# A hybrid encoder layer on eight cores: the second norm as a stream of its own, and the last tile's end in two halves of 256 tokens

## The chip, the cores and the metric

The kernel runs on the eight cores of one Trainium2 chip, one batch element of 4096 tokens on each core; the cores exchange nothing. The metric is the device time of the slowest core in microseconds. Engines: PE is TensorE (PEld its weight loads), DVE is VectorE, ACT is ScalarE, POOL is GpSimd, and SP's queue issues most of the DMA.

## The reference, cut to what matters

One layer, with the residual scaled by ALPHA; all of it is computed for x of 4096 by 1024 on each core. The change touches the last two lines.

```python
h = x @ w_in[l]                    # 1024 -> 8192, split into u, v, q, f, i, og, g_a, g_b
y_a = sgu_mixer(gelu(u), gelu(v), ...)
y_b = hgrn2_mixer(q, f_pre, i_in, og, ...)
merged = sigmoid(g_a) * (y_a @ w_branch[l, 0]) + sigmoid(g_b) * (y_b @ w_branch[l, 1])
x = layer_norm(ALPHA * x + merged @ w_out[l], ln1_g[l], ln1_b[l])
ffn = conv_ffn(x, ffn_w_up[l], ffn_conv_w[l], ffn_conv_b[l], ffn_w_down[l])   # 1024 -> 2*2816 -> 1024
ple = sigmoid(x @ ple_w_gate[l]) * (p[l] @ ple_w_proj[l])
x = layer_norm(ALPHA * x + ffn + ple, ln2_g[l], ln2_b[l])
```

## The kernel before

Everything is transposed: channels lie on the 128 partitions, tokens on the free axis. A core works through NT = 8 tiles of TT = 512 tokens. A 1024-channel quantity is KC = 8 blocks `dj` of 128x512, and almost every matmul is 128x128 weights against 512 token columns (`block`, L538, 8 of them to a block).

Each engine's program is made of a few generators, each yielding once per instruction or per group of matmuls: `f` is the front (input projection, spatial gating, recurrence, merge), `g` the front of tile 1, `o` the output projection and first norm, `b` the back (gate and value projections L538, convolution, per-layer embedding L726, down projection L737, second norm L560, L912 to L944, L984, L1315 to L1225). `weave` runs them in the order of a string in `TURNS`: "f10 g6" means ten steps of `f`, then six of `g`. There is such a string for every engine, SP's DMA order included, and one for PSUM banks ("bank"). So each engine's order is fixed when the program is written; every dependence is a wait on a counting semaphore, and each queue is in order. On PE the back of tile t is woven with the front of tile t+2; the last tile's back has nothing to be woven with.

The down projection of a tile: for each pair `dp` of output blocks, three weight pieces (8, 8 and 6 of the 22 hidden chunks) are multiplied, 176 matmuls in all. `dve_back` adds each finished bank to the residual (L1315), and `dve_sums` adds up the block (L1199, L1202) and its square (L1207), which ACT computes (L912, L918) into a buffer of the ring AC, the six `tb` buffers that the convolution uses as well. Then `act_ln` casts both sums to bf16 (L927, L930), `pe_ln` adds them over the partitions with a matmul by a constant matrix each (L560), ACT and DVE make the inverse deviation (L937, L1216, L941, L944), DVE subtracts the mean from eight blocks (L1220) and multiplies eight (L1225), ACT scales and shifts them (L984, "fin"), and SP stores each two of them to HBM (`sp_out`, L1484, 512 KB).

All of that is inside the streams `b`: on PE the norm's two matmuls are the last step of the tile's back, on ACT and DVE the norm stands between this tile's last step and the next tile's first.

Weights are read from HBM scratch into eight slots of 512 KB (`load`, L493). In steady state the front has five slots in turn and the back three; the last tile's back has all eight ("last"). SP waits until a slot's last reader is done, then issues. The residual buffer `resid` of tile t+2 is loaded from xT (`sp_resid`, L1459) once the result of tile t has left it, so this load waits on SP until the store has landed:

```python
else:
    S.wait_ge(*d_o[i].at(t - 2))
S.e.dma_start(out=part(ress[rown(t)], i), in_=xT[t, :, i * 1024:(i + 1) * 1024]).then_inc(*d_r[i].did(t))
```

All that SP has queued behind it waits too, weight loads included.

## Time and profile before

| | us |
|---|---|
| median of three runs | 2558.68 |
| lowest, highest | 2554.79, 2928.94 |
| the profiled execution, its own time | 2549.11 |
| its span on the slowest core (core 4), first to last instruction | 2547.6 |
| spans of the eight cores | 2502.2 to 2547.6 |

The profile is of the slowest core. Times of events are counted from the span's start; 1.5 us of the execution's time lie outside the span. The three runs hold one disturbed one, the highest. PE is the engine to watch: its idle time, and what ended it, tells where the span could be shorter. The trace of the other cores is there as well, in less detail here.

### The profile page before, as it was taken

The page shows a single profiled execution, that of the slowest core. Times are in us where ns is not written, and L with a number is a line of the kernel's source. Part 1 is how long each engine was busy: PE and PEld are TensorE (multiplying, and loading weights), DVE is VectorE, ACT ScalarE, POOL GpSimd, SP SyncE. Part 2 cuts the span into 40 slices and gives each one's busy share as a digit, 9 for nine tenths or more (in the row PEclk, how much of TensorE's full clock was granted, in tenths as well). Part 3 has the DMA queues.
Part 4 walks back from the last instruction along what each step waited for, and adds up shares of the span by engine and source line. Part 5 has one row for each costly group of instructions (what it writes and reads, how often), then busy time and mean ns, then how long its engine had stood idle before and what let it go on. Part 6 is the DMA issues. An engine that isn't in the chain of part 4 may idle for free.

```text
span 2547.6 us, 37651 instructions; the slowest of 8 cores (2502.2 to 2547.6 us)
## 1 busy us (share of the span) xinstructions
PE 2425.3 (95%) x12916; PEld 1237.3 (49%) x13154; DVE 1627.5 (64%) x2889; ACT 1423.2 (56%) x2411; POOL 177.8 (7%) x485
## 2 busy tenths in 40 slices
PE   6998999899999999999999999999999999999997
PEld 2556544354554445444554455544555454544443
DVE  2656539564766757475774857747576575857664
ACT  3876215564744758266672757627484475825452
POOL 2000001110000001000000000000000000100010
PEclk9977899899999999999999999999999999999998
...
GB/s 181 163 83 137 165 165 154 220 227 223 190 157 157 211 153 201 150 157 202 173 163 155 162 198 208 141 150 203 157 193 157 155 198 139 198 191 106 217 145 82
DMA packets 122727, 432.22 MB, mean 170 GB/s; under 512 B 13616, under 2 KB 13744, under 8 KB 122544
## 3 DMA queue, kind: packets, MB, share of 16 engines
...
q14 instruction: 70, 0.57, 0.1%
...
## 4 chain that ended last, share of the span: by engine, by line
PE 80%; DMA 12%; DVE 3%; ACT 3%; issue 1%; POOL 0%; SPq 0%; ACTq 0%; POOLq 0%; DVEq 0%
PE pg L538 57%; PE pg L737 11%; PE pg L650 4%; PE pg L582 3%; DMA outT<-sb_resid 2%; DMA sb_xbf<-xT 1%; DMA sb_wsl<-scr_v 1%; DMA scr_gt<-sb_wsl 1%; DMA sb_wsl<-w_dn 1%; PE pg L726 1%; DMA sb_wsl<-w_up 1%; DMA scr_dn<-sb_wsl 1%; DVE sb_resid L1220 1%; PE pg L701 1%; DMA scr_r<-sb_ft 1%
## 5 line engine op out<-in xcount | busy, mean ns | idle before, releaser
L538 PE MATMUL pg<-sb_xbf,sb_wsl 128*128 128x512 bf16 x6252 | 1441.1, 384 | 48.9 <-DMA sb_xbf<-xT 21.4
L538 PEld LDWEIGHTS pg<-sb_xbf,sb_wsl 128*128 128x128 bf16 x6400 | 627.0, 99 | 801.5 <-issue 116.5
L737 PE MATMUL pg<-sb_arena,sb_wsl 128*128 128x512 bf16 x1366 | 312.8, 380 | 4.6 <-DMA sb_wsl<-w_dn 2.4
L1178 DVE SCALAR_TENSOR_TENSOR sb_ta<-sb_ta,pg 128x512 f32<-128x512 f32 x112 | 76.9, 687 | 227.2 <-PE pg L538 227.2
L878 ACT ACTIVATE sb_ta<-pg 128x512 f32<-128x512 f32 x112 | 66.9, 598 | 273.0 <-PE pg L538 265.2
L737 PEld LDWEIGHTS pg<-sb_arena,sb_wsl 128*128 128x128 bf16 x1408 | 136.6, 98 | 160.3 <-issue 6.7
L1280 DVE SCALAR_TENSOR_TENSOR sb_tb<-sb_gs,sb_cst,sb_tb 128x512 f32<-128x512 f32 x176 | 131.7, 748 | 98.7 <-ACT sb_tb L966 86.5
L958 ACT ACTIVATE sb_gs<-pg 128x512 f32<-128x512 f32 x176 | 104.6, 594 | 135.3 <-PE pg L538 129.6
L1398 POOL COPY sb_cy<-sb_gs 128x2 f32<-128x2 f32 x176 | 55.7, 316 | 1529.0 <-ACT sb_gs L958 1526.7
L650 PE MATMUL pg<-sb_wsl,sb_xbf 128*128 128x256 bf16 x1024 | 127.5, 286 | 11.4 <-DMA sb_wsl<-scr_v 9.2
L966 ACT ACTIVATE sb_tb<-pg,sb_cst 128x512 f32<-128x512 f32 x176 | 136.4, 775 | 0.0
L1284 DVE SCALAR_TENSOR_TENSOR sb_tb<-sb_gs,sb_cst,sb_tb 128x512 f32<-128x512 f32 x176 | 131.6, 748 | 3.0
L1294 DVE TENSOR_TENSOR sb_arena<-pg,sb_tb 128x512 bf16<-128x512 f32 x176 | 114.5, 683 | 17.9 <-PE pg L538 12.9
L582 PE MATMUL pg<-sb_wsl,sb_xbf 128*128 128x256 bf16 x1024 | 123.7, 277 | 1.0 <-DMA sb_wsl<-w_in 1.0
L650 PEld LDWEIGHTS pg<-sb_wsl,sb_xbf 128*128 128x128 bf16 x1024 | 103.9, 102 | 34.9 <-issue 16.9
L971 ACT ACTIVATE sb_tb<-sb_tb 128x512 f32<-128x512 f32 x176 | 102.6, 629 | 25.8 <-DVE sb_tb L1284 25.0
L582 PEld LDWEIGHTS pg<-sb_wsl,sb_xbf 128*128 128x128 bf16 x1024 | 101.2, 99 | 23.9 <-issue 2.0
L538 PE MATMUL pg<-sb_yb,sb_wsl 128*128 128x512 bf16 x439 | 101.9, 379 | 0.5
L538 PE MATMUL pg<-sb_ya,sb_wsl 128*128 128x512 bf16 x435 | 100.1, 379 | 0.7
L1066 DVE SCALAR_TENSOR_TENSOR sb_hb<-sb_ft,pg 128x512 bf16<-128x512 f32 x56 | 38.4, 686 | 96.0 <-ACT sb_ft L801 96.0
L538 PE MATMUL pg<-sb_vn,sb_wsl 128*128 128x512 bf16 x436 | 98.0, 379 | 1.6 <-DVE sb_vn L1184 1.0
L1315 DVE TENSOR_TENSOR sb_resid<-sb_resid,pg 128x512 f32<-128x512 f32 x56 | 38.4, 685 | 76.7 <-PE pg L737 76.7
...
## 6 DMA issues: line engine op xcount, KB each, us to landing
sb_wsl<-scr_gt SPq DMA_DIRECT2D x77, 512.0 KB, 3.7
sb_wsl<-scr_vl SPq DMA_DIRECT2D x77, 512.0 KB, 3.9
sb_wsl<-scr_dn SPq DMA_DIRECT2D x56, 512.0 KB, 3.7
sb_wsl<-w_in POOLq DMA_DIRECT2D x31, 512.0 KB, 11.0
outT<-sb_resid SPq DMA_DIRECT2D x28, 512.0 KB, 7.6
sb_wsl<-scr_pg SPq DMA_DIRECT2D x28, 512.0 KB, 3.5
sb_resid<-xT SPq DMA_DIRECT2D x24, 512.0 KB, 9.0
sb_wsl<-scr_u SPq DMA_DIRECT2D x24, 512.0 KB, 4.4
```

Of the source, the lines that this page charges most:

```text
L538: m = P.e.matmul(out[:], lhsT=w[:, k * 256 + j * 128:k * 256 + (j + 1) * 128], rhs=rhs[:, k, :], start=(k == 0), stop=(k == KC - 1))
L582: m = P.e.matmul(out[:, ti * 256:(ti + 1) * 256], lhsT=xbf[:, k, b * 128:(b + 1) * 128], rhs=w[:, k * 256:(k + 1) * 256], start=(k == 0), ...
L650: m = P.e.matmul(out[:, c * 256:(c + 1) * 256], lhsT=xbf[:, k, b * 128:(b + 1) * 128], rhs=ws[c][:, k * 256:(k + 1) * 256], start=(k == 0) ...
L737: m = P.e.matmul(outs[s][:], lhsT=w[:, k * 256 + s * 128:k * 256 + (s + 1) * 128], rhs=arena[:, k0 + k, :], start=(k0 + k == 0), stop=(k0 ...
L878: A.go(e.activation(out=th, in_=PS.of(n, t, dj)[:], func=AF.Tanh, scale=0.5)).then_inc(*act_f.did(n, t, dj))
L958: A.go(e.activation(out=g_[:, 2:TT + 2], in_=PS.of("gt", t, c)[:], func=AF.Copy)).then_inc(*act_b.did("gs", t, c))
L966: A.go(e.activation(out=ac, in_=PS.of("gt", t, c)[:], func=AF.Identity, bias=cs("cb", c, 1), scale=cst[:, cw0 + 2:cw0 + 3])).then_inc(*act ...
L971: A.go(e.activation(out=AC.of("ac", t, c), in_=AC.of("ac", t, c), func=AF.Gelu_apprx_tanh)).then_inc(*act_b.did("ge", t, c))
L1178: V.go(e.scalar_tensor_tensor(out=th, in0=th, scalar=1.0, in1=PS.of(n, t, dj)[:], op0=ALU.add, op1=ALU.mult)).then_inc(*dve_f.did(n, t, dj))
L1280: V.go(e.scalar_tensor_tensor(out=ac, in0=g_[:, 1:TT + 1], scalar=cst[:, cw0 + 1:cw0 + 2], in1=ac, op0=ALU.mult, op1=ALU.add)).then_inc(*d ...
L1284: V.go(e.scalar_tensor_tensor(out=ac, in0=g_[:, 0:TT], scalar=cst[:, cw0:cw0 + 1], in1=ac, op0=ALU.mult, op1=ALU.add)).then_inc(*dve_b.did ...
L1294: V.go(e.tensor_tensor(out=arena[:, c, :], in0=PS.of("vl", t, c)[:], in1=AC.of("ac", t, c), op=ALU.mult)).then_inc(*dve_b.did("vl", t, c))
```

## The change

The second norm leaves `b` and becomes a stream `n` on PE, ACT and DVE with counters of its own (`pe_n`, `act_n`, `dve_n`). Its squares no longer go to the ring AC, but to the two `lnt` buffers, which the first norm uses as well. `halves(t)` gives one piece of 512 tokens for tiles 0 to 6 and two pieces of 256 for tile 7: its down projection, sums, norm and store are done for tokens 0 to 255 over blocks 0 to 7, and then for 256 to 511 over blocks 6, 7, 4, 5, 2, 3, 0, 1. The weights of pairs 3 and 2 are used for both pieces while they lie in their slots; those of pairs 1 and 0 are loaded again. All strings of `TURNS`, banks included, are new.

```diff
+        def halves(t):
+            if t < NT - 1:
+                return [((), slice(0, TT), tuple(range(KC)))]
+            return [((0,), slice(0, HT), tuple(range(KC))), ((1,), slice(HT, TT), (6, 7, 4, 5, 2, 3, 0, 1))]
...
+            if t == NT - 1:
+                for dp in (1, 0):
+                    for k0, nk in DN_K:
+                        out.append((("dn", t, dp, k0, 1), w_dn[dp][:, k0 * 256:(k0 + nk) * 256], nk * 256, [(pe_b, ("dk", t, dp, k0, 1))]))
...
-                for dp in range(4):
-                    outs = [bank(P, ("dn", t, 2 * dp + s), (dve_b, ("dn", t, 2 * dp + s))) for s in range(2)]
...
-                pe_ln(P, pe_b, act_b, dve_b, t, "l2")
-                yield
+                for tag, cols, order in halves(t):
+                    for dj in order[::2]:
+                        dp = dj // 2
...
+                                    m = P.e.matmul(outs[i][:, 0:cols.stop - cols.start], lhsT=w[:, k * 256 + i * 128:k * 256 + (i + 1) * 128],
+                                                   rhs=arena[:, k0 + k, cols], start=(k0 + k == 0), stop=(k0 + k == FC - 1))
...
+        def pe_norm2(P):
+            for t in range(NT):
+                for tag, cols, order in halves(t):
+                    pe_ln(P, pe_n, act_n, dve_n, t, "l2", tag, cols, order[-1])
+                    yield
...
+        def act_norm2(A):
+            e = A.e
+            for t in range(NT):
+                for tag, cols, order in halves(t):
+                    yield from act_sums(A, act_n, dve_n, dve_b, t, "l2", tag, cols, order)
+                    yield from act_ln(A, act_n, pe_n, dve_n, t, "l2", tag, cols, order[-1])
...
+        def dve_norm2(V):
+            for t in range(NT):
+                for tag, cols, order in halves(t):
+                    for dj in order:
+                        yield from dve_sums(V, dve_n, act_n, dve_b, t, dj, "l2", "dn", tag, cols, order)
+                    yield from dve_norm(V, dve_n, act_n, pe_n, t, "l2", tag, cols, order)
...
         def sp_out(S):
             for t in range(NT):
-                for i in range(4):
-                    S.wait_ge(*act_b.at("fin", t, 2 * i + 1))
-                    S.e.dma_start(out=outT[t, :, i * 1024:(i + 1) * 1024], in_=part(ress[bown(t)], i)
-                                  ).then_inc(*d_o[i].did(t))
-                    yield
+                for tag, cols, order in halves(t):
+                    for dj in order[::2]:
+                        i = dj // 2
+                        S.wait_ge(*act_n.at("fin", t, dj + 1, *tag))
+                        S.e.dma_start(out=outT[t, :, i * 1024:(i + 1) * 1024].rearrange("p (k t) -> p k t", t=TT)[:, :, cols],
+                                      in_=ress[bown(t)][:, 2 * i:2 * i + 2, cols]).then_inc(*d_o[i].did(t))
+                        yield
...
         "pe": (
-        "f1 b5 f3 b2 f2 b1 f2 b1 f8 b1 f2 b1 f1 b1 f1 b2 f4 b1 f2 b2 f2 b1 f7 b9 f1 b1 f2 b1 f1 b1 f2 b1 f2 b1 f5 b3 f1 "
-        "b1 f1 b3 f2 b1 f6 b5 f10 b7 f29 b1 f1 b2 o8 b5 o1 b105"),
+        "b5 f10 b5 f24 b1 f2 b1 f1 b1 f2 b1 f1 b2 o8 f4 o1 f1 b1 f2 b1 f1 b1 f2 b3 f3 b1 f3 b1 f12 b1 f1 b4 f1 b5 f1 b1 "
+        "b5 f10 b4 f22 b1 f2 b1 f2 b1 f1 b1 f2 b1 f1 b2 o8 b4 o1 b39 n1 b68 n1 b9 n1"),
```

First place: the queue of SP around the store of tile 2's result (outT), among the loads of weights: `scr_v` are the four weight pieces of the value projection v of tile 4, and `sb_resid<-xT` the residual of tile 4. Before:

```order
L493 DMA sb_wsl<-scr_vl 128x2048
L493 DMA sb_wsl<-scr_gt 128x2048
L1484 DMA outT<-sb_resid 128x1024
L493 DMA sb_wsl<-scr_gt 128x2048
L1484 DMA outT<-sb_resid 128x1024 x2
L493 DMA sb_wsl<-scr_vl 128x2048
L1459 DMA sb_resid<-xT 128x1024
L1484 DMA outT<-sb_resid 128x1024
L1459 DMA sb_resid<-xT 128x1024
L493 DMA sb_wsl<-scr_v 128x2048
L1459 DMA sb_resid<-xT 128x1024 x2
L493 DMA sb_wsl<-scr_v 128x2048
```

Now:

```order
L513 DMA sb_wsl<-scr_v 128x2048 x2
L513 DMA sb_wsl<-scr_vl 128x2048
L513 DMA sb_wsl<-scr_v 128x2048 x2
L513 DMA sb_wsl<-scr_vl 128x2048
L513 DMA sb_wsl<-scr_ga 128x2048
L513 DMA sb_wsl<-scr_gt 128x2048 x2
L1528 DMA outT<-sb_resid 128x1024
L513 DMA sb_wsl<-scr_vl 128x2048
L1501 DMA sb_resid<-xT 128x1024
L1528 DMA outT<-sb_resid 128x1024
L513 DMA sb_wsl<-scr_vl 128x2048
L1501 DMA sb_resid<-xT 128x1024
```

The last two of the four loads of `scr_v` stood behind loads of the residual and the store; now all four stand ahead of the first store, and the next front loads behind them are `ga`, `a`, `gb` and `bb`. The stores are no longer together.

Second place: PE at the end of tile 6's down projection (L737 before, L755 now). L560, now L576, are the norm's two matmuls, and the L538 (L558) behind them is tile 7's gate and value projections. Before:

```order
L538 MATMUL pg<-sb_xbf,sb_wsl 128x512 x8
L726 MATMUL pg<-sb_pbf,sb_wpp 128x512 x2
L538 MATMUL pg<-sb_xbf,sb_wsl 128x512 x8
L726 MATMUL pg<-sb_pbf,sb_wpp 128x512 x2
L737 MATMUL pg<-sb_arena,sb_wsl 128x512 x176
L560 MATMUL pg<-sb_tlo,sb_onesD 128x512 x2
L538 MATMUL pg<-sb_xbf,sb_wsl 128x512 x360
```

Now:

```order
L558 MATMUL pg<-sb_xbf,sb_wsl 128x512 x8
L742 MATMUL pg<-sb_pbf,sb_wpp 128x512 x2
L755 MATMUL pg<-sb_arena,sb_wsl 128x512 x176
L558 MATMUL pg<-sb_xbf,sb_wsl 128x512 x56
L576 MATMUL pg<-sb_tlo,sb_onesD 128x512 x2
L558 MATMUL pg<-sb_xbf,sb_wsl 128x512 x304
```

The norm's two matmuls are put behind 56 matmuls of tile 7's gate projection.

Third place: PE at the end of the program, tile 7's down projection and norm. Before:

```order
L726 MATMUL pg<-sb_pbf,sb_wpp 128x512 x2
L538 MATMUL pg<-sb_xbf,sb_wsl 128x512 x8
L726 MATMUL pg<-sb_pbf,sb_wpp 128x512 x2
L737 MATMUL pg<-sb_arena,sb_wsl 128x512 x176
L560 MATMUL pg<-sb_tlo,sb_onesD 128x512 x2
L292 UNCONDITIONAL_BRANCH
```

Now:

```order
L558 MATMUL pg<-sb_xbf,sb_wsl 128x512 x8
L742 MATMUL pg<-sb_pbf,sb_wpp 128x512 x2
L755 MATMUL pg<-sb_arena,sb_wsl 128x256 x220
L576 MATMUL pg<-sb_tlo,sb_onesD 128x256 x2
L755 MATMUL pg<-sb_arena,sb_wsl 128x256 x132
L576 MATMUL pg<-sb_tlo,sb_onesD 128x256 x2
L295 UNCONDITIONAL_BRANCH
```

The 176 matmuls of 512 columns became 352 of 256; the first piece's norm stands behind the first 44 of the second piece, the second piece's at the end. On DVE, the 17 operations of the first piece's norm now stand ahead of nearly all sums of the second piece.

## Rows read from the trace of the kernel before

**Rows 1.** All cores: span and mean granted TensorE clock.

```profile
core 3: 2533.2 us, clock 0.985
core 4: 2547.6 us, clock 0.974
```

**Rows 2.** The page, busy time of each engine.

```profile
PE 2425.3 (95%) x12916; PEld 1237.3 (49%) x13154; DVE 1627.5 (64%) x2889; ACT 1423.2 (56%) x2411; POOL 177.8 (7%) x485
```

**Rows 3.** Waits of PE, whole span: us in total, times, longest.

```profile
PE pg L538 <- DMA sb_wsl<-w_up: 12.1, 5, 4.4
PE pg L650 <- DMA sb_wsl<-scr_v: 9.2, 4, 5.3
PE pg L560 <- ACT sb_tlo L927: 6.3, 3, 3.0
```

**Rows 4.** Timeline of PE, 2378 to 2400 us: start, length, what, [idle before].

```profile
2394.57 0.38 PE L560 MATMUL pg<-sb_tlo,sb_onesD 128*128 128x512 bf16 x1 [2.95 <-ACT sb_tlo L927]
2395.23 0.59 PE L560 MATMUL pg<-sb_tlo,sb_onesD 128*128 128x512 bf16 x1 [0.29 <-ACT sb_tlo L930]
```

**Rows 5.** Timeline, last down projection and what follows it.

```profile
2490.22 38.15 PE L737 MATMUL pg<-sb_arena,sb_wsl 128*128 128x512 bf16 x173
...
2532.68 0.69 DVE L1216 TENSOR_TENSOR sb_lnt<-pg,sb_lnt 128x512 f32<-128x512 f32 x1 [1.50 <-PE pg L560]
2533.29 4.86 DVE L1220 TENSOR_TENSOR sb_ft<-sb_ft,pg 128x512 f32<-128x512 f32 x8
2538.07 4.90 DVE L1225 TENSOR_TENSOR sb_ft<-sb_ft,sb_lnt 128x512 f32<-128x512 f32 x8
2538.79 5.75 ACT L984 ACTIVATE sb_ft<-sb_ft,sb_cst 128x512 f32<-128x512 f32 x8 [3.69 <-DVE sb_ft L1225]
```

**Rows 6.** Timeline of PE: 512-column matmuls, then 256-column ones.

```profile
313.80 1.89 PE L538 MATMUL pg<-sb_arena,sb_wsl 128*128 128x512 bf16 x8
315.53 1.89 PE L538 MATMUL pg<-sb_ya,sb_wsl 128*128 128x512 bf16 x8
...
515.75 3.66 PE L582 MATMUL pg<-sb_wsl,sb_xbf 128*128 128x256 bf16 x32
519.25 5.34 PE L538 MATMUL pg<-sb_xbf,sb_wsl 128*128 128x512 bf16 x23
```

**Rows 7.** Groups by line and shape: weight loads, DVE, ACT: busy, mean ns.

```profile
L582 PEld LDWEIGHTS pg<-sb_wsl,sb_xbf 128*128 128x128 bf16 x1024 | 101.2, 99 | 23.9 <-issue 2.0
...
L1085 DVE TENSOR_TENSOR sb_ft<-sb_ft,sb_elc 128x256 f32<-128x256 f32 x56 | 23.6, 422 | 1.1
...
L855 ACT ACTIVATE sb_sbf<-sb_sh,sb_gd 128x128 bf16<-128x128 f32 x168 | 54.1, 391 | 34.1 <-DVE sb_sh L1140 34.0
L918 ACT ACTIVATE sb_tb<-sb_resid 128x512 f32<-128x512 f32 x49 | 30.6, 624 | 49.1 <-DVE sb_resid L1315 49.1
```

**Rows 8.** Timeline of SP's queue, the chain, and PE's timeline, same place.

```profile
1269.71 6.08 SPq L1459 DMA_DIRECT2D sb_resid<-xT  x2
...
1263.89 11.50 DMA outT<-sb_resid
1275.88 10.14 DMA sb_wsl<-scr_v
...
1286.26 5.00 PE L650 MATMUL pg<-sb_wsl,sb_xbf 128*128 128x256 bf16 x32 [5.30 <-DMA sb_wsl<-scr_v]
```

**Rows 9.** DMA issues: size, median us from issue to landing.

```profile
outT<-sb_resid SPq DMA_DIRECT2D x28, 512.0 KB, 7.6
sb_wsl<-scr_v SPq DMA_DIRECT2D x24, 512.0 KB, 6.8
sb_wsl<-scr_dn SPq DMA_DIRECT2D x28, 384.0 KB, 3.3
```

**Rows 10.** Busy time and granted clock (PEclk), 100 to 300 us, cores 3, 4.

```profile
100.00:300.00 200.00, 182.06 (x1224) 110.82 (x1222) 136.19 (x278) 130.91 (x244) 14.28 (x27) 0.94 0.70 149
...
100.00:300.00 200.00, 181.16 (x1114) 110.70 (x1129) 129.52 (x268) 128.99 (x239) 12.50 (x24) 0.81 0.60 132
```

More of the change, by code:

```diff
@@ L402, in build @@
                   [((k, t), tm_of.get((k, t), (0, 1, 2, 3))) for r in [[0, 1]] + [[t] for t in range(2, NT)] for k in ("mix", "gate") for t in r])
-        LT = Ring([lnt[:, i, :] for i in range(2)], [("o", (0, 1))])
+        norms = [("l1", t) for t in range(NSH)]
+        for t in range(NT):
+            norms.append(("l2", t))
+            if t + NSH < NT:
+                norms.append(("l1", t + NSH))
+        LT = Ring([lnt[:, i, :] for i in range(2)], [(n, (0, 1)) for n in norms])
         def first(t):
@@ L899, in act_v, with act_sums @@
             yield
-        def act_sums(A, cnt, dve, ring, rph, t, which):
+        def act_sums(A, cnt, dve, made, t, which, tag=(), cols=slice(0, TT), order=tuple(range(KC))):
             e = A.e
-            for dj in range(KC):
-                if dj == 0:
+            r = ress[rown(t) if which == "l1" else bown(t)]
+            for dj in order:
+                if dj == order[0]:
                     prev = norm_before(which, t)
@@ L1203, in dve_sums @@
+                V.go(e.tensor_tensor(out=acc[:, 0, cols], in0=r[:, order[0], cols], in1=r[:, dj, cols], op=ALU.add)).then_inc(*cnt.did(which + "a", t, dj, *tag))
+            else:
+                V.wait_ge(*cnt.at(which + "a", t, order[n - 1], *tag))
+                V.wait_ge(*mcnt.at(made, t, dj, *tag))
+                V.go(e.tensor_tensor(out=acc[:, 0, cols], in0=acc[:, 0, cols], in1=r[:, dj, cols], op=ALU.add)).then_inc(*cnt.did(which + "a", t, dj, *tag))
             yield
-            V.wait_ge(*act.at(which + "sq", t, dj))
@@ L1205, in dve_sums @@
-            if dj > 1:
-                V.wait_ge(*cnt.at(which + "s", t, dj - 1))
-            V.go(e.tensor_tensor(out=acc[:, 1, :], in0=acc[:, 1, :], in1=ring.of(which + "sq", t, dj), op=ALU.add)).then_inc(*cnt.did(which + "s", t, dj))
+            V.wait_ge(*act.at(which + "sq", t, dj, *tag))
+            if n > 1:
+                V.wait_ge(*cnt.at(which + "s", t, order[n - 1], *tag))
+            V.go(e.tensor_tensor(out=acc[:, 1, cols], in0=acc[:, 1, cols], in1=LT.of(which + "sq", t, dj, *tag)[:, cols], op=ALU.add)
+                 ).then_inc(*cnt.did(which + "s", t, dj, *tag))
@@ L1217, in dve_norm @@
             yield
-            for dj in range(KC):
-                V.wait_ge(*act.at(which + "sq", t, dj))
-                V.go(e.tensor_tensor(out=r[:, dj, :], in0=r[:, dj, :], in1=PS.of(which + "mb", t)[:], op=ALU.subtract)).then_inc(*cnt.did(which + "sub", t, dj))
+            for dj in order:
+                V.wait_ge(*act.at(which + "sq", t, dj, *tag))
+                V.go(e.tensor_tensor(out=r[:, dj, cols], in0=r[:, dj, cols], in1=PS.of(which + "mb", t, *tag)[:, 0:n], op=ALU.subtract)
+                     ).then_inc(*cnt.did(which + "sub", t, dj, *tag))
@@ L1221, in dve_norm @@
                 yield
-            for dj in range(KC):
-                V.wait_ge(*act.at(which + "ex", t))
-                V.wait_ge(*cnt.at(which + "sub", t, dj))
-                V.go(e.tensor_tensor(out=r[:, dj, :], in0=r[:, dj, :], in1=rs, op=ALU.mult)).then_inc(*cnt.did(which + "mul", t, dj))
+            for dj in order:
+                V.wait_ge(*act.at(which + "ex", t, *tag))
+                V.wait_ge(*cnt.at(which + "sub", t, dj, *tag))
+                V.go(e.tensor_tensor(out=r[:, dj, cols], in0=r[:, dj, cols], in1=rs, op=ALU.mult)).then_inc(*cnt.did(which + "mul", t, dj, *tag))
```

186 lines of the change are left out of this document (92 added, 94 removed), and 144 rows, old and new, of the table TURNS.

## The prediction

> **What bounds the kernel now.** I read the spans of all cores first. Core 4 is the slowest with 2547.6 us at a mean granted clock of 0.974, the next one, core 3, has 2533.2 at 0.985 [rows 1]. The page then says that PE is busy 95% of the span, and no other engine over 64% [rows 2]: the kernel is a stream of matmuls, 2425.3 us long, with 122.3 us of holes. An edit pays here only where it closes one of these holes, so the third view is that of PE's waits [rows 3]. On core 4 it has 12.1 us for `w_up` (the first loads of the back's weights at 400 to 500 us, which the change doesn't touch), 9.2 us for `scr_v`, and 6.3 us for the first matmul of a norm (L560, behind the cast at L927). Two of these three L560 waits are 3 us long. One is at 2394.57, after tile 6's down projection, where PE sits 2.95 and then 0.29 us [rows 4]; the other is at the end of the program. Last I read the end: the down projection of tile 7 ends at 2490.22 + 38.15 = 2528.37, and the span at 2547.6, so for 19.2 us PE has no work but the two norm matmuls [rows 5]. The change speaks to three places: this end, the hole at 2394.57, and the wait for `scr_v`.
>
> **Part 1, the end in two pieces.** Before, from 2528.37 on [rows 5]: 4.31 us until DVE's L1216 starts (the last sums, two casts, two matmuls), 0.61 until its first subtraction, 4.78 until the first multiplication (eight subtractions), 0.72 until the first "fin", 5.75 for eight of these, which ends at 2544.54, and 3.06 for the last store and what ends the span. The sum is 19.2.
>
> Now only the second piece of 256 tokens is left after the last matmul. DVE at 512 columns starts one of the eight subtractions each 4.78 / 8 = 0.60 us. At 256 columns the nearest row is L1085 with 0.422 busy [rows 7]; a 512-column one shows 0.69 busy where it starts each 0.60 to 0.61, so I take 0.08 off and get 0.35. For ACT, 128 columns take 0.391 and 512 take 0.624 [rows 7], which is 0.155 less for 256 columns less; "fin" then starts each 0.71 - 0.155 = 0.55, and the last one is 0.65 long. So: sums, casts and matmuls 2.9 (between 0.57 and 1 times 4.31, near the lower end, as most of it is DVE work), 0.35, 8 x 0.35 = 2.8, 0.45, 7 x 0.55 + 0.65 = 4.5, and 3.06 for the store, which I leave although it has half the bytes. That is 14.1 instead of 19.2, a gain of 5.1.
>
> What it adds on PE: 352 matmuls of 256 columns instead of 176 of 512. Eight 512-column ones take 315.53 - 313.80 = 1.73 us, 0.216 each; 32 of 256 columns take 519.25 - 515.75 = 3.50, 0.109 each [rows 6]. So 38.5 us instead of 38.0, +0.5. The first piece's norm matmuls now stand inside the stream, +0.2. PE waits 3 us for such a norm right behind the down projection [rows 4]; here 44 matmuls, 4.8 us, stand between, which hides it.
>
> The 176 further weight loads are hidden as well: each of the 32 matmuls of L582 has a load of its own, of 0.099 us [rows 7], and still one starts each 0.109. The Trainium skill ("TensorE: Matmul & The Clock Gate", section "The mechanism") says that a weight load overlaps running matmuls only when its row group differs; here all loads use the whole array. By that rule the change would add 176 x 0.099 = 17.4 us; the rows speak against it, and it is the fourth rival.
>
> Six weight pieces (pairs 1 and 0) are loaded again. The first two take slots that the first piece has long left. The other four wait for slots in the second piece. Counted from its start (44 matmuls are 4.8 us, a piece of 8 chunks 1.75), these come free at about 6.9, 8.6, 9.9 and 9.9 us, and are needed at 13.4, 14.7, 16.4 and 18.2. A load of `scr_dn` lands in 3.3 us, the slowest kind, `scr_v`, in 6.8 [rows 9]: at 3.3 to 3.7 each all come in time with 2 to 3 us to spare, at 6.8 the second comes 0.7 late. Cost 0, at most 1.
>
> Part 1 is -5.1 + 0.5 + 0.2 = -4.4. Its bounds: if everything but the store halves, -8.1 + 0.7 = -7.4; if nothing is gained behind the last matmul and a reload is late, +1.7.
>
> **Part 2, tile 6's norm.** Its two matmuls move behind 56 of tile 7's gate projection, 56 x 0.216 = 12.1 us of work that was ready before, as it started at once behind them. The hole of 2.95 + 0.29 = 3.2 us goes [rows 4]. What is later for it is tile 6's "fin" and store, by 9 us, and at 2400 us nobody waits for these: -3.2. Bounds -3.2 and 0 (if that gate projection then waits for weights instead).
>
> **Part 3, the stores in SP's queue.** The longest wait for `scr_v`: SP has a residual load in hand that waits until the store of 1263.89 has landed, 11.50 us later. So it holds the queue from 1269.71 for 6.08 us, the fourth `scr_v` is issued at 1275.88, needs 10.14 us, and PE stands 5.30 us at 1286.26 [rows 8]. The four waits of this kind sum to 9.2 [rows 3]. With the new order all four `scr_v` stand ahead of the first store, so this wait goes. The stores and residual loads are not gone, though. They now come one or two at a time, each residual load one weight load behind its store, with `ga`, `a`, `gb` and `bb` queued behind. A store lands in 7.6 us [rows 9], and a weight load is due each 3.5 us (two blocks of 1.73 [rows 6]), so SP is held about 4 us, up to four times per tile. The front's loads run four slots ahead, 13.8 us; 4 held and 6.8 landing leave 3 in hand. With 11.5 and 10.1 as in [rows 8] it is 8 + 10.1 = 18.1, 4.3 late. Bounds: -9.2 (nothing comes back) and, as the rival below, +22.6. I take half of the gain, -4.6, nearer to the end without stalls, since the median landings leave a margin.
>
> **The rest.** Squares in the `lnt` buffers and not in `tb`, norm steps of DVE and ACT spread between others, the banks' order: in steady state ACT is 56% busy and DVE 64% [rows 2], and PE covers it. The start of the program is reordered too, with the same work: 0.
>
> **Sum:** -4.4 - 3.2 - 4.6 = -12.2 us. The profiled execution took 2549.11 (2547.6 of span and 1.5 around it), so it becomes 2536.9. The median of the runs shown is 9.6 above the profiled execution, so I predict **2546.5**.
>
> **The rivals.**
> 1. *The wait moves and grows (slower).* Each of the six tiles whose store is followed by a residual load pays 5.3 us, as tile 2 did, at `ga`, `a` or `gb`: 31.8 instead of 9.2, +22.6. With parts 1 and 2 that is +15.0, 2573.7. It turns the change into a loss when these stalls pass 9.2 + 7.6 = 16.8 us, 2.8 per tile. For it: four places per tile instead of one, and landings of 10 to 11.5 us do occur [rows 8]. Against it: the median landings [rows 9], and the front's lead of 13.8 us.
> 2. *The opening.* Between 100 and 300 us core 4 was granted 0.81 of the clock and core 3 0.94, with the same busy time [rows 10]. These levels mix stretches at 1.2 and at 2.4 GHz. The matmuls there are in another order now; if that removes what set core 4 back, core 3 decides, 14.4 us shorter [rows 1]: 2532.1. Against it: nothing in the work says so, and another core may fall instead.
> 3. *The two halves gain nothing.* In the second piece DVE has 17 norm operations of the first ahead of it from about 5.2 us on, then 22 others, 39 x 0.35 = 13.7, so it is through at 18.9 where PE ends at 19.6. With waits between them DVE can be later than PE, and the end is as long as before: +1.7 - 3.2 - 4.6 = -6.1, 2552.6.
> 4. *Weight loads in the open:* +17.4 - 12.2 = +5.2, 2563.9. Rows 6 and 7 speak against it.
>
> **How the numbers follow.** Forecast 64%, first rival 10%, second 12%, third 12%, fourth 2%. The forecast's own range is 2539 (both first bounds: -7.4 - 3.2 - 9.2) to 2557 (+1.7 - 3.2 + 0). Toward the second rival I widen to 2524, as both can fall together and the three runs lie 4 us apart even without the disturbed one, and toward the first to 2566: two in ten are left out at most. A measurement can tell about 2% from no change, which is 51 us. No case reaches that: all holes that the change speaks to are 19.2 + 3.2 + 9.2 = 31.6 us together. I leave 2% for faster by more, 2% for slower by more, and 96% within.
>
> **What would show it.** Right: from the last down-projection matmul to the span's end 14 us instead of 19; no idle time at the norm's matmuls behind tile 6; `scr_v` gone from PE's waits, and under 5 us for `ga`, `a`, `gb`, `bb` together; 256-column matmuls each 0.109 us. Wrong: waits for these four loads of 3 us per tile; a wait for `scr_dn` in the last 20 us; DVE still at sums two or more us after the last matmul; another clock than 0.81 and 0.94 in the opening; or new waits in the middle of tiles for ACT or DVE, which I cost at nothing.

## The result and the profile after

The changed kernel takes 0.9892 of the time before, interval 0.9858 to 0.9926, which is 1.1% or about 28 us less. On a second chip it was 0.9944, interval 0.9931 to 0.9958 (14 us less). The median of the first four runs is 2573.71 (2525.18 to 2858.96), against 2556.73 of before on the same chip: it holds disturbed runs, which all ratios and means below leave out. The profiled execution took 2528.62, 20.5 us less than that of before. The forecast was 12.2 us less than 2558.68, so the measured gain is larger by both.

All cores first, span and granted clock, in answer to [rows 1]:

```profile
core 0: 2522.5 us, clock 0.977
...
core 4: 2487.5 us, clock 0.991
core 5: 2492.7 us, clock 0.988
core 6: 2527.1 us, clock 0.974
```

Two cores need 2490 us and six need 2517 to 2527. That gap of 30 us is more than twice the whole gain that was forecast, and the clock goes with it. Everything below falls into these two halves: what a core gains, and what the slowest core keeps of it.

The page of core 6, in answer to [rows 2]: 122.3 us without a matmul before are 85.7 now (2527.1 - 2441.4). The busy time is longer than before in spite of that, because many of its matmuls ran at a lower clock. Of the 416 matmuls more, 176 are the second piece; nearly all others are records that are missing in the trace before, which has 13154 weight loads.

```profile
PE 2441.4 (97%) x13332; PEld 1251.1 (50%) x13332; DVE 1646.2 (65%) x2928; ACT 1416.2 (56%) x2420; POOL 182.5 (7%) x485
```

PE's waits on core 6, whole span (us in total, times, longest), in answer to [rows 3]:

```profile
PE pg L558 <- DMA sb_xbf<-xT: 19.8, 7, 11.8
PE pg L558 <- DMA sb_wsl<-w_up: 14.2, 11, 3.8
PE pg L710 <- ACT sb_sbf L877: 10.1, 6, 4.7
...
PE pg L608 <- DVE sb_vn L1290: 6.4, 1, 6.4
...
PE pg L558 <- DVE sb_ta L1192: 2.5, 3, 0.8
...
PE pg L576 <- ACT sb_tlo L950: 1.9, 1, 1.9
```

`scr_v` is gone, and of the norm's waits only the one at the very end is left. Two long ones are new: 6.4 us for `sb_vn`, once, and 4.7 us as the longest for `sb_sbf`. Both lie in the opening; PE resumes behind them at 252.2 and 228.9 us.

The end of core 6, in answer to [rows 5] (start, length, what, [idle before]):

```profile
2498.85 0.38 PE L576 MATMUL pg<-sb_tlo,sb_onesD 128*128 128x256 bf16 x2
2499.07 14.85 PE L755 MATMUL pg<-sb_arena,sb_wsl 128*128 128x256 bf16 x132
...
2516.84 2.73 DVE L1254 TENSOR_TENSOR sb_ft<-sb_ft,pg 128x256 f32<-128x256 f32 x8
2519.49 2.76 DVE L1260 TENSOR_TENSOR sb_ft<-sb_ft,sb_lnt 128x256 f32<-128x256 f32 x8
2519.94 4.04 ACT L1014 ACTIVATE sb_ft<-sb_ft,sb_cst 128x256 f32<-128x256 f32 x8 [2.02 <-DVE sb_ft L1260]
```

The last matmul ends at 2499.07 + 14.85 = 2513.92 and the span at 2527.1, so 13.2 us lie behind it, where before had 19.2. DVE has no idle time in front of its two rows of eight, as the first piece's norm is long through.

The steady state, 700 to 2400 us, PE's waits of the slowest core: the kernel before (core 4), then the changed one (core 6).

```profile
PE pg L694 <- ACT sb_sbf L855: 9.7, 5, 2.1
PE pg L650 <- DMA sb_wsl<-scr_v: 7.2, 3, 5.3
PE pg L560 <- ACT sb_tlo L927: 3.0, 1, 3.0
```

```profile
PE pg L710 <- ACT sb_sbf L877: 5.4, 5, 1.8
PE pg L558 <- DVE sb_ta L1192: 2.5, 3, 0.8
```

Summed over all such rows in this stretch, PE idles 18.6 to 34.7 us before, by core (mean 26.3), and 10.0 to 12.3 us after (mean 11.0). The forecast spoke to two of these three rows; the fall of the first, 4.3 us, comes from the new order of the tiles.

Last the opening, the place of [rows 10]: busy time and granted clock (the third number from the right) of core 4, then of core 6.

```profile
240.00:260.00 20.00, 13.33 (x89) 8.05 (x90) 17.57 (x30) 5.45 (x8) 2.66 (x5) 0.83 1.02 229
260.00:280.00 20.00, 19.95 (x92) 9.00 (x93) 7.86 (x12) 4.67 (x8) 1.59 (x3) 1.00 0.88 193
300.00:400.00 100.00, 97.31 (x445) 43.99 (x452) 56.02 (x90) 33.47 (x52) 9.92 (x21) 1.00 0.63 146
```

```profile
240.00:260.00 20.00, 13.61 (x96) 8.64 (x95) 17.54 (x31) 5.45 (x8) 2.66 (x5) 0.82 0.88 185
260.00:280.00 20.00, 20.00 (x78) 8.31 (x77) 9.37 (x14) 2.97 (x6) 1.06 (x2) 0.81 0.88 215
300.00:400.00 100.00, 100.00 (x383) 41.45 (x382) 35.17 (x53) 17.39 (x29) 5.47 (x11) 0.81 0.47 106
```

Both cores wait the same 6.39 us for `sb_vn`, until 250.2 and 252.2 us; the timeline of core 4:

```profile
250.18 1.44 PE L608 MATMUL pg<-sb_wsT,sb_vn 128*128 128x128 bf16 x12 [6.39 <-DVE sb_vn L1290]
```

During this wait the clock falls to 0.50 on both cores, and behind it it rises to 1.00 again. Core 4 stays there. Core 6, in smaller stretches, doesn't:

```profile
249.00:255.00 6.00, 2.77 (x16) 1.85 (x17) 5.31 (x9) 2.56 (x4) 0.00 (x0) 0.50 1.02 202
256.00:259.00 3.00, 3.00 (x30) 2.00 (x29) 2.65 (x5) 0.00 (x0) 0.00 (x0) 1.00 1.05 176
260.00:264.00 4.00, 4.00 (x17) 1.69 (x16) 3.90 (x6) 0.90 (x2) 0.00 (x0) 0.81 1.00 211
415.00:420.00 5.00, 5.00 (x21) 2.08 (x20) 4.97 (x11) 1.62 (x3) 0.00 (x0) 0.81 0.51 138
421.00:425.00 4.00, 4.00 (x20) 1.85 (x19) 0.38 (x1) 1.20 (x3) 0.30 (x2) 1.00 0.41 125
```

From 259.5 us on it works at 0.81, with no hole of PE to explain it: 78 matmuls in 20 us instead of 92. This lasts until 420.9 us, beyond the next idle time of PE (1.8 us at 402 to 404), which brings 3.4 us at 0.50 and then 0.81 again. Later in the program this core stays at 0.97 to 1.00 in nearly every stretch of 50 us, 0.86 in one at 470. I call such a core *set back*. 161 us at 0.81 are 161 x 0.19 = 31 us lost, a little less where PE would have idled anyway. On core 6 the timeline shows what a matmul costs there:

```profile
300.70 2.27 PE L558 MATMUL pg<-sb_ya,sb_wsl 128*128 128x512 bf16 x8
302.80 2.28 PE L558 MATMUL pg<-sb_arena,sb_wsl 128*128 128x512 bf16 x8
```

Eight in 2.10 us, 0.262 each, against the 0.216 of [rows 6] at 1.00, which is 2.4 GHz. The lower level, 1.2 GHz, is the 0.50 of the rows above. Neither gives 0.262, so this 0.81 is no mixture, as I took it to be: it is a level of its own. The Trainium skill ("TensorE: Matmul & The Clock Gate", section "Seeing it yourself") names such a state, a current limit at 13/16 or 1.95 GHz that takes a whole die once three of its cores run dense matmuls. The level agrees (0.81, 0.262 us). The rest doesn't: here one neighbour pair of cores has it while the other pair of the die keeps 1.00, as cores 4 and 5 beside 6 and 7, and in this execution the die runs dense matmuls at 1.00 from 421 us on, against the 1.95 GHz that the rule would have it at.

### The profile page after: what moved, and what is told of

It is laid out like the page before. It is cut to its first block, busy times and chain, and to the rows that moved or that the text cites. A ratio compares the mean times of both kernels' runs of the same rounds, so it can differ in the third digit from the quotient of the medians.

```text
span 2527.1 us, 38541 instructions; the slowest of 8 cores (2487.5 to 2527.1 us)
## 1 busy us (share of the span) xinstructions
PE 2441.4 (97%) x13332; PEld 1251.1 (50%) x13332; DVE 1646.2 (65%) x2928; ACT 1416.2 (56%) x2420; POOL 182.5 (7%) x485
## 4 chain that ended last, share of the span: by engine, by line
PE 91%; DMA 4%; ACT 2%; DVE 1%; issue 0%; POOL 0%; ACTq 0%; POOLq 0%; SPq 0%; DVEq 0%
PE pg L558 66%; PE pg L755 12%; PE pg L598 4%; PE pg L666 4%; DMA sb_wsl<-w_up 2%; DMA sb_xbf<-xT 1%; PE pg L742 1%; DMA scr_vl<-sb_wsl 1%; PE pg L717 1%; DMA sb_wsl<-scr_gt 1%; PE pg L681 1%; PE pg L690 1%; PE pg L710 0%; PE pg L711 0%; PE pg L608 0%
## 5 line engine op out<-in xcount | busy, mean ns | idle before, releaser
L558 PE MATMUL pg<-sb_xbf,sb_wsl 128*128 128x512 bf16 x6400 | 1460.8, 385 | 41.8 <-DMA sb_xbf<-xT 19.8
L558 PEld LDWEIGHTS pg<-sb_xbf,sb_wsl 128*128 128x128 bf16 x6400 | 627.8, 99 | 804.3 <-issue 113.0
L755 PE MATMUL pg<-sb_arena,sb_wsl 128*128 128x512 bf16 (+1 forms) x1584 | 315.8, 355 | 0.5 <-DVE sb_sh L1170 0.4
L755 PEld LDWEIGHTS pg<-sb_arena,sb_wsl 128*128 128x128 bf16 x1584 | 153.5, 98 | 143.8 <-issue 1.4
L598 PE MATMUL pg<-sb_wsl,sb_xbf 128*128 128x256 bf16 x1024 | 119.8, 273 | 0.8 <-ACT sb_resid L828 0.8
L666 PE MATMUL pg<-sb_wsl,sb_xbf 128*128 128x256 bf16 x1024 | 118.6, 274 | 0.3 <-ACT sb_ft L886 0.2
L996 ACT ACTIVATE sb_tb<-sb_tb 128x512 f32<-128x512 f32 x176 | 103.6, 625 | 13.0 <-DVE sb_tb L1319 12.5
L598 PEld LDWEIGHTS pg<-sb_wsl,sb_xbf 128*128 128x128 bf16 x1024 | 99.6, 98 | 20.9 <-issue 1.3
L666 PEld LDWEIGHTS pg<-sb_wsl,sb_xbf 128*128 128x128 bf16 x1024 | 99.9, 98 | 18.2 <-issue 1.3
L558 PE MATMUL pg<-sb_yb,sb_wsl 128*128 128x512 bf16 x448 | 105.8, 387 | 0.0
L558 PE MATMUL pg<-sb_ya,sb_wsl 128*128 128x512 bf16 x448 | 104.8, 387 | 0.0
L558 PE MATMUL pg<-sb_vn,sb_wsl 128*128 128x512 bf16 x448 | 101.9, 390 | 1.8 <-DVE sb_vn L1214 1.8
L941 ACT ACTIVATE sb_lnt<-sb_resid 128x512 f32<-128x512 f32 x91 | 55.6, 625 | 85.2 <-DVE sb_resid L1077 45.6
```

The source lines that it names most:

```text
L558: m = P.e.matmul(out[:], lhsT=w[:, k * 256 + j * 128:k * 256 + (j + 1) * 128], rhs=rhs[:, k, :], start=(k == 0), stop=(k == KC - 1))
L598: m = P.e.matmul(out[:, ti * 256:(ti + 1) * 256], lhsT=xbf[:, k, b * 128:(b + 1) * 128], rhs=w[:, k * 256:(k + 1) * 256], start=(k == 0), ...
L666: m = P.e.matmul(out[:, c * 256:(c + 1) * 256], lhsT=xbf[:, k, b * 128:(b + 1) * 128], rhs=ws[c][:, k * 256:(k + 1) * 256], start=(k == 0) ...
L755: m = P.e.matmul(outs[i][:, 0:cols.stop - cols.start], lhsT=w[:, k * 256 + i * 128:k * 256 + (i + 1) * 128], rhs=arena[:, k0 + k, cols], s ...
L996: A.go(e.activation(out=AC.of("ac", t, c), in_=AC.of("ac", t, c), func=AF.Gelu_apprx_tanh)).then_inc(*act_b.did("ge", t, c))
```

## The experiments

Twelve kernels ran, four each on chips B, C and D, with before beside them each time (A is the chip of the first measurement, and may be one of these). A core counts as set back if its mean clock is under 0.9825. The means are core spans in us; the last two columns are the slowest core of a run in which no core is set back, and of one with some. Small differences in this table say little: before, measured twice on chip D, has kept means of 2523.1 and 2520.5, and from chip to chip they differ by up to 4.8.

| kernel | chip | set back | kept, mean | set back, mean | none | some |
|---|---|---|---|---|---|---|
| changed (first profile's chip) | A | 16 of 24 | 2491.1 | 2520.8 | - | 2524.8 |
| before | B | 13 of 168 | 2525.3 | 2544.7 | 2535.3 | 2548.2 |
| x1_stream | B | 6 of 64 | 2521.6 | 2546.3 | 2532.7 | 2550.6 |
| x2_halves | B | 2 of 56 | 2517.7 | 2546.1 | 2530.9 | 2550.2 |
| x3_sp | B | 2 of 64 | 2513.3 | 2530.6 | 2520.5 | 2535.5 |
| a_again (changed) | B | 12 of 32 | 2491.7 | 2518.0 | - | 2520.8 |
| before | C | 7 of 184 | 2521.9 | 2532.1 | 2534.6 | 2538.0 |
| x5_whole | C | 40 of 80 | 2496.7 | 2526.4 | 2501.1 | 2529.1 |
| x7_three | C | 6 of 88 | 2505.5 | 2528.2 | 2511.6 | 2532.4 |
| x8_open | C | 4 of 40 | 2488.9 | 2507.1 | 2493.1 | 2510.6 |
| x9_front | C | 22 of 64 | 2527.7 | 2555.1 | 2533.9 | 2560.2 |
| before | D | 10 of 104 | 2523.1 | 2537.0 | 2534.4 | 2542.9 |
| x6_norm6 | D | 2 of 56 | 2520.7 | 2542.4 | 2532.1 | 2546.8 |
| x10_early | D | 2 of 40 | 2493.6 | 2521.2 | 2497.7 | 2521.9 |
| x11_late | D | 0 of 40 | 2487.8 | - | 2492.0 | - |
| before, beside x12 | D | 6 of 48 | 2520.5 | 2545.2 | 2534.6 | 2549.8 |
| x12_fill | D | 0 of 40 | 2489.4 | - | 2493.6 | - |

So a core that keeps its clock gains 34 us, 2525.3 to 2491.7. The changed kernel had set-back cores in each of the seven runs counted, and that takes most of it back.

The table also tells the two gains, 28 and 14 us, apart. On chip B the changed kernel's slowest core is 27.4 us under that of before where before has set-back cores (2548.2), and 14.5 under it where before has none (2535.3), as in most of its runs. In the first measurement the profiled execution of before had two such cores (4 and 5, at 0.974), and its times, 2548.59 to 2558.68, are those of a run with some; of the other executions there only the times are on record.

### The parts alone

**a_again**, the changed kernel, no edit.

> The changed kernel as it is, timed beside the others on one chip. My account of its gain has three parts (end in two pieces -6.0 us by the profiles, tile 6's norm -3.2, the wait for scr_v -9, sum -18, 0.993 of before) and leaves about 9 of the 27.6 us of the measured ratio 0.9892 open. Theory A (three places): the ratio is 0.993 and the rest was another opening clock on the slowest core. Theory B (the new order of the whole program gives more than these places): the ratio is 0.989 again.

Measured: 0.9944 [0.9931, 0.9958]. The number is near theory A's 0.993, but the kept cores say theory B: they gain 33.6 us, and the three places of the forecast were to give 18.

**x1_stream**: the changed kernel's code, in the order of before and with its last tile whole.

```diff
-            if t < NT - 1:
-                return [((), slice(0, TT), tuple(range(KC)))]
-            return [((0,), ...
+            return [((), slice(0, TT), tuple(range(KC)))]
```

> The second norm is a stream of its own with its squares in the lnt buffers, but every engine keeps the order of before step for step, and no tile is halved. Theory A: 0 us (1.000), PE's waits as before. Theory B with the buffers as its cause: -5 us or more, as convolution buffers come free earlier. If the two lnt buffers were too few it would be slower, by some 0.6 us per square that waits, 8 squares in 8 tiles, up to +30 us where PE waits for it.

Measured: 1.000 [0.997, 1.003], theory A by the slowest core: the stream of its own and the `lnt` buffers show no gain by themselves. Kept cores are at 2521.6 against 2525.3, which is little more than two measurements of one kernel differ by.

**x2_halves**: x1 with the last tile in two pieces.

```diff
 pe
-... o8 b5 o1 b31 n1 b72 n1
+... o8 b5 o1 b31 n1 b75 n1 b9 n1
```

> As x1_stream, but tile 7's end in two pieces, with the steps of the changed kernel behind its per-layer embedding. Both theories: -6 us against x1_stream (13.2 us from the last down-projection matmul to the span's end instead of 19.2, 0.7 more before it), ratio 0.998; PE's waits for scr_v (about 9 us) and behind tile 6 (3.2 us) stay.

Measured: 0.9987 [0.9954, 1.0021], inconclusive by the slowest core. Kept cores gain 3.9 us over x1, near the forecast's 4.4, but again little more than such means differ by; the trace of the end carries more weight (13.2 us against 19.2).

**x3_sp**: the kernel before, and SP alone edited: the last two `scr_v` loads go ahead of the residual loads.

```diff
-... o1 w1 o2 w1 r1 o1 r1 f1 r2 f1 w1 f1 ...
+... o1 w1 o2 w1 f1 o1 f1 r4 w1 f1 ...
```

> The kernel before with one edit: in SP's order the last two loads of scr_v of each tile stand ahead of the residual loads that wait for a store. Theory A: PE's wait for scr_v goes, -7 to -9 us, ratio 0.997, and nothing comes back for it. Rival: the stall moves to the loads behind (ga, gt, vl) and the time stays, 1.000; PE's waits then name these.

Measured: 0.9947 [0.9928, 0.9965], by itself as much as the whole change on this chip. In 700 to 2400 us of its profiled execution no core has a wait for `scr_v` left, and PE's idle time there is 16.9 to 20.6 us, mean 18.6. In x1, with before's order on the same chip, it is 17.3 to 33.1, mean 24.2 (before, chip A: 18.6 to 34.7). So the mean falls by 5.6 and the worst core by 12.5, in one execution each. The metric is the slowest core, so an edit that removes a wait whose length differs from core to core is worth more than its mean: in runs with no set-back core the slowest gains 14.8 us, a kept core 12.0 on the mean.

**x6_norm6**: x1 with tile 6's norm matmuls two steps later on PE, and its statistics earlier on ACT.

```diff
 pe
-... o8 b5 o1 b31 n1 b72 n1
+... o8 b5 o1 b33 n1 b70 n1
 act
-... n21 b74 n21
+... n8 b4 n13 b70 n21
```

> The order of before with the stream and buffers of its own for the second norm, and one move: tile 6's norm matmuls stand behind 7 steps of tile 7 instead of 5, and ScalarE's statistics of tile 6 ahead of what it does for these. Theory 1 (the idle of 2.95 + 0.29 us at these matmuls in before goes): 3.2 us less on cores that keep their clock than the same kernel without the move (2521.6 with the stream alone, so 2518 to 2519), and the idle at these matmuls 0 to 0.3 us. Theory 2 (two steps are 1 us of cover at most, the statistics end later than the matmuls): 1 us less, an idle of 2 us or more left there.

The text misstates the step: built were 2 steps of tile 7 (16 matmuls) ahead of the norm's instead of none, where the changed kernel has 7. Measured: 0.9987 [0.9955, 1.0019], inconclusive. The trace decides by its row for these matmuls, 2340 to 2380 us on core 3:

```profile
PE pg L576 <- ACT sb_tlo L950: 2.0, 1, 2.0
```

Two steps are 3.6 us of work and hide only 1.2 of the 3.2 us, as the cast that the norm waits for comes later as well: theory 2. The changed kernel, which puts 7 steps ahead of them, has no idle time there.

**x5_whole**: the changed kernel with its last tile whole (the edit of x1's diff, and the tail of the strings as before).

> The changed kernel with its last tile's down projection and norm whole again. Theory 1 (the halves shorten the way behind the last matmul from 19.2 to 13.2 us and cost 0.5 us of extra weight loads): 5.5 us slower than the changed kernel on the cores that keep their clock (2497 instead of 2491.7), slowest core 2526 to 2530, 19 to 20 us behind the last matmul. Theory 2 (the halves gain nothing, their 112 extra matmuls take what the shorter end gives): 2491 to 2493 on the kept cores, and the slowest within 1 us of the changed kernel.

Measured: 0.9963 [0.9939, 0.9987]; kept cores 2496.7. Its core 3, from the last matmuls on:

```profile
2464.77 7.72 PE L755 MATMUL pg<-sb_arena,sb_wsl 128*128 128x512 bf16 x35
...
2483.03 5.75 ACT L1014 ACTIVATE sb_ft<-sb_ft,sb_cst 128x512 f32<-128x512 f32 x8 [3.61 <-DVE sb_ft L1260]
```

The last matmul ends at 2472.49 and the span at 2491.8: 19.3 us, against 13.2. Theory 1: the halves are worth some 5 us, 6.1 less the 0.9 that they cost on PE. (They add 176 matmuls, not 112.) The means of kept cores allow 3.9 (x2 against x1) to 7.8 (x5 against x8, which differ in the opening too).

**x7_three**: the order of before with the three edits together (x2, x3, x6).

> The order of before with three edits alone: SP issues the last two scr_v loads ahead of the residual loads, tile 7's end comes in two pieces, and tile 6's norm matmuls stand behind 7 steps of tile 7. Theory 1 (the three places named in the prediction explain what a core that keeps its clock gains; the rest of the reordering is worth nothing): kept cores at 2495 or lower (before 2525.3, changed kernel 2491.7), slowest core at 2500, ratio 0.985. Theory 2 (they add up by what each gave alone: 12 us for the loads, 4 for the halves, 3 for the norm): kept cores at 2505 to 2508, slowest at 2512 to 2516, ratio 0.990 to 0.992, and the rest of the 34 us, 14 us, is from the reordering of the tiles in between.

Measured: 0.9927 [0.9903, 0.9951], kept cores 2505.5: theory 2 (built with 2 steps ahead of tile 6's norm, as in x6). The three places that the forecast names are worth 16.4 us on a kept core (2521.9 before), and the slowest core gets all of that (by the ratio 18.5 us, and 23.0 where no core is set back), as this opening rarely sets a core back. The other 16.6 us, down to x8's 2488.9, come from the order behind the opening, 2.0 of them from the norm of tile 6, which in x7 still waits that long. One tile's length shows a small part of it, busy time of PE in before, x7 and x8, from the start of a first norm to the next, rounded to 1 us (before: core 0; x7 and x8: core 3):

```profile
782.00:1085.00 303.00, 298.28 (x1647) 1.00 0.55 174
```

```profile
779.00:1079.00 300.00, 297.19 (x1643) 1.00 0.55 176
```

```profile
779.00:1079.00 300.00, 298.09 (x1648) 1.00 0.57 176
```

Idle are 4.7, 2.8 and 1.9 us. Over 700 to 2400 us PE idles 26.3 us before (mean of the cores), 16.9 in x7 and 10.4 in x8. The start times of the first norms in the two profiles place the rest. On the cores that kept their clock, x8 is 5.6 us ahead of x7 at the first norm at 780 us (780.3 against 785.9 on the mean), gains 7.7 over the next five, up to some 2290 us, and 1.9 from there to the end: 15.2 in all. So a third of it lies between 374 and 780 us.

### The opening

All engines' strings have a point up to which both kernels have issued the same steps: the first norm, at 374 us. There I exchanged them.

**x8_open**: the changed kernel with before's opening. **x9_front**: before with the changed kernel's opening.

```diff
 pe (x8_open)
-f10 g6 f1 g1 f4 g1 f1 g2 f9 g3 f1 g3 ... o8 g3 o9 b17 o1 b3 ...
+f10 g6 f1 g1 f4 g1 f1 g2 f10 g1 f1 g5 ... o8 g3 o9 b17 o1 b3 ...
```

> The changed kernel with one part undone: up to the first norm behind tile 1's ga, a, gb and bb (some 370 us) all engines keep the order of before; from there the order of the changed kernel, with its halves. Theory 1 (the changed kernel's opening order sets cores back to the lower granted clock in the opening: 12 of 32 and 16 of 24 of its cores were, at 25 to 30 us each, against 13 of 168 of before): the set-back cores become as rare as in before (under 1 in 8), cores that keep their clock stay at 2491 to 2494, and the slowest core of a run comes out at 2496 to 2505, ratio 0.982 to 0.988 on a chip where the changed kernel has 0.994. Theory 2 (what sets the cores back is not the order of the opening but, say, the other buffers of the norm or chance): a third of the cores is still set back, the slowest at 2518 to 2525, ratio 0.993 to 0.995. Theory 3 (the shorter time of the cores that keep their clock comes from the opening itself, not from the order behind it): the kept cores rise to 2515 to 2520.

> The mirror of the kernel before: only its opening (up to the first norm, some 370 us) has the changed kernel's order, everything behind it is as before. Theory 1 (the opening order sets cores back): at least a quarter of its cores are set back, nearly every run has one, so the slowest core is at 2545 to 2550, where before has 2535 without and 2548 with one: ratio 1.002 to 1.005. Theory 2 (the opening order has no part): set-back cores as rare as in before (13 of 168), ratio 0.998 to 1.001. Theory 3 (the new opening order is itself quicker on a core that keeps its clock): kept cores at 2520 or lower, where before's mean is 2525.3.

Measured: x8 0.986 [0.9823, 0.9898], x9 1.0063 [1.0028, 1.0098]. On one and the same chip the changed kernel's opening sets back 22 of 64 cores ahead of before's order (x9) and 40 of 80 ahead of its own (x5); before's opening sets back 7 of 184, 6 of 88 (x7) and 4 of 40. Set-back cores come in pairs, so runs are the safer count: 15 of 18 runs with the one opening have some, 8 of 39 with the other. Theory 1 holds in both directions, and theory 3 falls in both: x8's kept cores are as quick as the changed kernel's, x9's are no quicker than before's. So the opening's order costs the slowest core of most runs 25 to 30 us (x9 came out dearer than its theory 1 had it, 2560.2 instead of 2550), and x8, which differs from the changed kernel in nothing else, comes out ahead of both kernels: 0.986 of before, where the changed kernel had 0.9892 and 0.9944. (The intervals of 0.986 and 0.9892 overlap; the two never ran on one chip.)

Where the cores fall is the same each time. In the profiles of the changed kernel, a_again, x5 and x9, all 16 set-back cores fall behind the wait for `sb_vn`, which ends at 250 to 253 us. With before's opening the few that fall (8 cores in four profiles) do so behind a wait of 3.78 us for `sb_pbf`, which ends at 110 us, and are back at 1.00 from 282 on. In the changed kernel's opening that wait is 3.04 us long, and no core fell there; nor did any behind the wait of 4.72 us that ends at 229.

**x10_early** and **x11_late**: only one part of the changed opening goes back to before's order: the first 85 us (100 steps of PE, 150 of ACT, 140 of DVE), or the rest, with SP and POOL. PE's strings:

```diff
 x10_early
-f10 g6 f1 g1 f4 g1 f1 g2 f9 g3 f1 g3 ...
+f10 g6 f1 g1 f4 g1 f1 g2 f10 g1 f1 g5 ...
 x11_late
-... f3 g2 f2 g2 f2 g1 f1 g1 f4 g1 f1 g2 f2 g2 f2 g3 f5 ...
+... f2 g1 f2 g1 f2 g2 f7 g3 f1 g1 f2 g2 f7 g5 ...
```

> The changed kernel; the first part of its opening (PE's first 100 turns, some 85 us) has the order of before, the second part, up to the first norm, the changed kernel's own, with its two longest waits of PE there (4.72 us at 222 to 227 and 6.39 us at 244 to 250). Theory 1 (cores are set back where PE resumes behind the second of these waits; in the profiles of the changed kernel and of the opening moved into before all 16 set-back cores fell there and stayed at 0.81 to some 405 us): a third of the cores or more still set back at 252 us, the slowest core of nearly every run at 2518 or more, ratio 0.993 to 0.996. Theory 2 (the first part of the opening decides, by the state in which it leaves the clock): set-backs in under 1 core of 8, none at 252 us, the slowest at 2497 to 2505, ratio 0.985.

> The changed kernel; the first part of its opening (some 85 us) is its own, the second, up to the first norm, has the order of before, so the waits of 4.72 and 6.39 us go. Theory 1 (the resumption behind the 6.39 us wait sets cores back): no core falls at 252 us; kept cores at 2489 to 2492; slowest core of a run 2493 to 2498 where none falls elsewhere, ratio 0.982 to 0.986, which beats both kernels. Under theory 1 it stays open whether the fall at 110 us, seen in 13 of 168 cores of before and in 4 of 40 with before's whole opening, but in none of the changed kernel's profile, goes too: then all runs are at 2497 or less. Theory 2 (the first part decides): set-backs as in the changed kernel, slowest at 2518 to 2525, ratio 0.994.

Measured: x10 0.986 [0.9796, 0.9925], x11 0.9815 [0.9771, 0.986]. No core fell in x11, as its theory 1 had it, and its slowest core, 2492.0, is 42 us under that of before without a set-back: with x12 below it is the fastest kernel of the study, ahead of both. But x10 came out as its theory 2 said: the two waits of 4.72 and 6.40 us stand where they stood, and 2 of 40 cores are set back instead of a third or more. On its core 3, behind the same wait:

```profile
240.00:260.00 20.00, 13.60 (x91) 8.33 (x89) 17.23 (x30) 6.05 (x9) 2.65 (x5) 0.83 0.83 173
260.00:280.00 20.00, 20.00 (x104) 9.36 (x102) 10.94 (x17) 3.74 (x7) 1.06 (x2) 1.00 1.00 219
```

**x12_fill**: the changed kernel in its own order, with the wait filled by matmuls of constants (their result is overwritten).

```diff
                 out = bank(P, ("mix", t, g), (dve_f, ("m1", t, g)))
+                for _ in range(22 if (t, g) == (1, 0) else 0):
+                    P.e.matmul(out[:], lhsT=ones[:], rhs=wsT[:, 0:4, :].rearrange("p g t -> p (g t)"), start=True, stop=True)
                 P.wait_ge(*dve_f.at("vn", t, 3))
```

> The changed kernel, same order on all engines, with 22 matmuls of constants (128x512, 0.216 us each, 4.75 us in all) added in front of the 12 that wait 6.39 us for sb_vn at 244 to 250 us; they write the PSUM bank that the 12 then overwrite, and fill most of the idle time. Theory 1 (the idle of 6.39 us ahead of the resumption at 252 us is what sets cores back): the idle shrinks to under 2 us, no core or under 1 in 8 falls there, slowest core 2493 to 2503, ratio 0.982 to 0.986. Theory 2 (the idle is a place where a fall shows, not its cause; what leads to it is the whole course of the opening up to there, as the runs with one half of before's opening suggest): a third of the cores or more falls all the same, there or within the dense stretch behind it, slowest 2518 to 2525, ratio 0.993 to 0.996.

Measured: 0.9807 [0.9769, 0.9846], no core set back. Its core 4 at the place (the edit shifts the lines behind it by two):

```profile
252.60 0.83 PE L610 MATMUL pg<-sb_wsT,sb_vn 128*128 128x128 bf16 x12 [1.65 <-DVE sb_vn L1292]
```

```profile
240.00:260.00 20.00, 18.25 (x123) 10.67 (x124) 18.05 (x31) 5.45 (x8) 2.66 (x5) 1.00 0.84 176
260.00:280.00 20.00, 19.89 (x93) 9.04 (x93) 9.00 (x14) 4.67 (x8) 1.59 (x3) 1.00 1.00 233
```

The filled wait has gone to 1.65 us, and with it the fall of the clock to 0.50 at this place. Theory 1's numbers came true (the ratio is a little better still), but this isn't yet its proof. x10, x11 and x12 ran on chip D, where the changed kernel itself did not, and x10, which keeps the wait, has hardly a set-back there either. What is shown, on chip C alone, is that the opening's order makes the difference (x8 and before against x5 and x9). That the wait of 6.39 us is its active part fits the place where all 16 fell, and x12; that chip D rarely sets cores back in this way would explain x10, x11 and x12 as well (before did have them there, 16 of 152). It stays open; the changed kernel on chip D would be the run to settle it.

## Why the prediction was right, and where it missed

The forecast, 12.2 us less, has the right sign. On the first chip the gain is more than double that (28 us), on the second it is close (14 us). That it is close there is luck: two terms that the forecast put at 0 are large and of opposite sign. On the first chip 0.9892 x 2558.68 = 2531 lies below the forecast's own range (2539 to 2557), inside the wider one, and nearest to the second rival's 2532.1. That is an accident too, as this rival wanted the set-back of the slowest core to vanish, and it became the rule.

- **Part 1, the end in two pieces**, -4.4: held. Behind the last matmul 13.2 us, forecast 14.1. By terms: to the first subtraction 2.9 (3.25), eight of them 2.65 (2.8), 0.45 (0.45), "fin" 4.04 (4.5), store and rest 3.1 (3.06). "Fin" shrinks more than I had worked out. x5 puts the whole at some 5.
- The cost on PE: 132 matmuls in 14.85 us, 0.1125 each (0.109), each with its own weight load. The whole down projection, the first piece's norm matmuls included, takes 39.1 us (2474.84 to 2513.92), 0.9 more than before (0.7). The fourth rival did not come. It had by its side the rule of the Trainium skill ("TensorE: Matmul & The Clock Gate", section "The mechanism") that a load overlaps only with another row group; the trace after contradicts the rule here as rows 6 and 7 did.
- **Part 2, tile 6's norm**, -3.2: held in the changed kernel, where the idle time is gone. x6 shows that two steps would not have done: they hide 1.2 us.
- **Part 3, SP's stores**, -4.6: right mechanism, size too small. The wait goes and nothing of it comes back at `ga`, `a`, `gb` or `bb`. Alone it is worth 12.0 us on kept cores (x3). I had halved the term by an argument from landing times, and had taken it from one core's row, 9.2. Against x1, which has before's order too, it is 8.3. What lies beyond the idle time that x3 takes away (5.6) has no row.
- **"The rest", 0: the step that failed.** In it I said that ACT and DVE are busy 56% and 64% [rows 2] and PE covers their order. x7 against x8 puts the order behind the opening at -16.6 us for a kept core, 2.0 of it part 2's wait at tile 6's norm. Some 6.5 of these show as PE's waits: 16.9 to 10.4 us in 700 to 2400, of which `sb_sbf`, which ACT writes, is 4.3 (9.7 to 5.4) and the norm 2.0. Another 5.6 lie ahead of 780 us. Which waits these are, and what the remaining few are, stays open.
- **"The start of the program is reordered too, with the same work: 0": the second half of the same step.** It costs the slowest core some 28 to 30 us by the clock: x5 has 2529.1 with set-back cores and 2501.1 in its one run without; x8 has 2493.1 without, and of the 36.0 between 2529.1 and that some 5 are the halves.
- The same row was misread in the first place: I took 0.81 in the opening for a mixture of 1.2 and 2.4 GHz. That holds for core 3's 0.94. Core 4's 0.81 is a level of its own, held from 119 to 281 us but for some 20 us at 0.50.
- The second rival named the place, with the other sign: I had priced it as a gain of 14.4 and wrote "another core may fall instead". That is what happened, in most runs. The price itself was fair: before with and without set-back cores differs by 12.9 (2548.2 and 2535.3 on chip B). The first rival (the wait grows) and the third (halves gain nothing) did not come.
